# Global attention: scaled, negated scores out of PSUM with their minimum, exponential in place, copy between the heads

## The diff under test

The maximum and its scaling become one instruction that writes the scores, scaled by a negated root, to SBUF and keeps their minimum; it waits for the SBUF slot. The exponential works there in place with scale -1, as in the other shapes. The roots are negated after their reciprocal. The next scores wait for that instruction rather than for the exponential. In the wide shape VectorE's copy of head 0 stands between the two heads' instructions.

```diff
                 def scores(t):
                     s = pairs[t]
                     if shape.wide and t:
-                        pe.wait_ge(p_exp, exped + 2 * t)
+                        pe.wait_ge(p_max, scored + 2 * t)
...
                     act.wait_ge(p_max, base + 2 * t + h + 1)
-                    if shape.wide and 2 * t + h > 2:
-                        act.wait_ge(p_turned, turned + 2 * t + h - 2)
...
-                    if shape.wide:
-                        act.activation(out, scores_of(shape, t, h)[0:s.M, 0:s.n], ACT.Exp, bias=top,
-                                       scale=root_of(t, h)[0:s.M], accum_out=total).then_inc(p_exp, 1)
-                    else:
-                        act.activation(out, out, ACT.Exp, bias=top, scale=-1.0, accum_out=total).then_inc(p_exp, 1)
+                    act.activation(out, out, ACT.Exp, bias=top, scale=-1.0, accum_out=total).then_inc(p_exp, 1)
...
                     if shape.wide:
-                        ve.tensor_reduce(top, scores, AX.X, ALU.max, negate=True)
-                        settle()
-                        ve.tensor_tensor(top, top, root_of(t, h)[0:s.M], ALU.mult).then_inc(p_max, 1)
+                        if 2 * t + h > 2:
+                            ve.wait_ge(p_turned, turned + 2 * t + h - 2)
+                        ve.tensor_tensor_reduce(slot_of(shape, t, h)[0:s.M, 0:s.n], scores,
+                                                nought[0:s.M].to_broadcast([s.M, s.n]), root_of(t, h)[0:s.M], 3.0e38,
+                                                ALU.add, ALU.min, top).then_inc(p_max, 1)
                         return
...
                 for t in range(len(pairs)):
-                    if t + 1 < len(pairs):
+                    if shape.wide:
+                        if t + 1 < len(pairs):
+                            first(t + 1, 0)
+                        keep(t)
+                        if t + 1 < len(pairs):
+                            first(t + 1, 1)
+                    elif t + 1 < len(pairs):
                         for h in range(2):
                             first(t + 1, h)
                     if later is not None and t == 1:
                         later()
                     invert(t)
-                    keep(t)
+                    if not shape.wide:
+                        keep(t)
...
                         ve.reciprocal(q_root[:, 0:24], q_root[:, 0:24])
+                        settle()
+                        ve.tensor_scalar(q_root[:, 0:24], q_root[:, 0:24], -1.0, None, ALU.mult)
...
                             ve.reciprocal(q_root[:, 24:34], q_root[:, 24:34])
+                            settle()
+                            ve.tensor_scalar(q_root[:, 24:34], q_root[:, 24:34], -1.0, None, ALU.mult)
```

More of the change, by code:

```diff
@@ L295, in build @@
         q_root = sb("q_root", [P, 2 * 17])
+        nought = sb("nought", [P, 1])
         ps = ctx.enter_context(nc.psum_tensor("ps", [P, 2 * N_ACC, BANK], F32))
@@ L2062, in _ @@
             ve.memset(q_root[:, :], 1.0)
+            ve.memset(nought[:, :], 0.0)
             ve.memset(aux[:, 1, SEQ:], 0.0)
```

## The program it belongs to

```python
# q (B, L, 8, 64), k and v (B, L, 2, 64), L = 528; q and k rms-normed, rotated
s = einsum('bqhd,bkhd->bhqk', q, k) * 64 ** -0.5
p = softmax(s, axis=-1)
o = einsum('bhqk,bkhd->bqhd', p, v)
```

## The kernel as it stood

| what | before |
|---|---|
| median of the runs | 3877.36 us |
| profiled execution, its time / its span | 3877.08 us / 3875.5 us |
| TensorE, VectorE, ScalarE, GpSimd busy | 94%, 46%, 28%, 34% |
| mean granted TensorE clock (share of full speed) | 0.976 |
| second layer's global attention, stretch 3255 to 3345 us: TensorE / VectorE / ScalarE busy | 72.26 / 50.31 / 45.03 us of 90 |
| maximum (L1756), 128x528, mean | 703 ns |
| scaling of the maximum (L1758), 128x1, mean | 160 ns |
| exponential (L1242), 128x528, and its accumulator read, mean | 791 ns, 191 ns |
| VectorE's copy (L1783) / ScalarE's copy (L1253), 128x640, mean | 804 / 704 ns |

### Its profile

How to read it: one execution, slowest core, us unless ns; L and a number is a source line. 1 busy time by engine, 2 the same in 40 slices (tenths; PEclk the granted TensorE clock), 3 DMA queues, 4 the chain that set the end, 5 groups by cost and what they waited for, 6 DMA issues and landing times.

```text
span 3875.5 us, 70561 instructions
## 1 busy us (share of the span) xinstructions
PE 3643.5 (94%) x27376; PEld 3249.6 (84%) x27376; DVE 1770.3 (46%) x2800; ACT 1067.2 (28%) x1622; POOL 1316.6 (34%) x568
## 2 busy tenths in 40 slices
PE   7898998999799999999899999999999999999998
PEld 5676776333599998989699999999999898899998
DVE  5546446111442475333565335433573435474246
ACT  4233222011321224333432122222233333432122
POOL 2332342233243441314044444344422222144443
PEclk9999998999899999999999999999999999999999
DMA  3221225898222221312022222222222221122222
GB/s 108 71 81 55 75 90 199 319 352 316 100 91 89 91 89 39 94 60 88 7 87 87 95 85 96 78 93 87 92 67 63 79 69 61 34 87 88 93 88 92
DMA packets 104092, 390.71 MB, mean 101 GB/s; under 512 B 23008, under 2 KB 23136, under 8 KB 91488
## 3 DMA queue, kind: packets, MB, share of 16 engines
q1 hardware_dynamic: 86048, 369.20, 28.5%
q10 hardware_dynamic: 4032, 10.40, 0.8%
q0 software_dynamic: 13824, 8.44, 0.7%
HBM read 438.28 MB, written 16.78 MB: 117 GB/s over the span
## 4 chain that ended last, share of the span: by engine, by line
PE 79%; issue 11%; DVE 4%; POOL 2%; DVEq 1%; DMA 1%; ACT 1%; POOLq 0%; SPq 0%; ACTq 0%
PE ps L610 64%; PE ps L931 4%; PE ps L941 2%; PE ps L729 2%; PE ps L716 2%; POOL w_lo L2534 2%; PE ps L742 2%; DVEq L1562 1%; PE ps L923 1%; DVE weigh L1756 1%; PE ps L642 0%; DMA e_w_lo<-in_wexp,cs 0%; PE ps L746 0%; DVE kb L1656 0%; DVE t L1790 0%
## 5 line engine op out<-in xcount | busy, mean ns | idle before, releaser
L2534 POOL TENSOR_TENSOR w_lo<-raw,w_hi 128x1024 fp32r<-128x1024 f32 (+1 forms) x466 | 1219.1, 2616 | 2275.6 <-ACT w_hi L1166 2275.5
L1166 ACT ACTIVATE w_hi<-raw 128x1024 fp32r<-128x1024 f32 (+1 forms) x466 | 514.6, 1104 | 1981.0 <-PE ps L610 1955.8
L610 PE MATMUL ps<-h_hi,w_hi 128*128 128x264 f32 (+1 forms) x4656 | 1022.6, 296 | 33.4 <-ACT aux L1183 9.1
L610 PE MATMUL ps<-h_lo,w_hi 128*128 128x264 f32 (+1 forms) x4656 | 1015.1, 294 | 0.0
L610 PE MATMUL ps<-h_hi,w_lo 128*128 128x264 f32 (+1 forms) x4656 | 1013.8, 294 | 0.0
L610 PEld LDWEIGHTS ps<-h_hi,w_hi 128*128 128x128 f32 x4656 | 743.0, 190 | 55.3 <-issue 10.0
L610 PEld LDWEIGHTS ps<-h_hi,w_lo 128*128 128x128 f32 x4656 | 739.1, 190 | 14.2
L610 PEld LDWEIGHTS ps<-h_lo,w_hi 128*128 128x128 f32 x4656 | 738.9, 190 | 14.0 <-issue 0.5
L610 PE MATMUL ps<-hid_hi,w_hi 128*128 128x264 f32 (+2 forms) x2376 | 542.9, 298 | 16.8 <-POOL w_lo L2534 12.1
L610 PE MATMUL ps<-hid_hi,w_lo 128*128 128x264 f32 (+2 forms) x2376 | 540.3, 298 | 0.0
L610 PE MATMUL ps<-hid_lo,w_hi 128*128 128x264 f32 (+2 forms) x2376 | 538.6, 297 | 0.0
(11 more groups left out here) (362 smaller groups left out, 3559.9 us busy)
## 6 DMA issues: line engine op xcount, KB each, us to landing
raw<-in_w SPq DMA_DIRECT2D x402, 512.0 KB, 3.5
raw<-in_w SPq DMA_DIRECT2D x64, 704.0 KB, 4.0
e_hid_hi<-in_wexp SPq DMA_DIRECT2D x24, 1024.0 KB, 6.0
e_hid_lo<-in_wexp SPq DMA_DIRECT2D x24, 1024.0 KB, 10.2
merged<-in_wexp SPq DMA_DIRECT2D x16, 1024.0 KB, 6.2
e_h_lo<-in_wexp SPq DMA_DIRECT2D x16, 1024.0 KB
e_h_hi<-in_wexp SPq DMA_DIRECT2D x16, 1024.0 KB, 7.2
aux<-in_tab ACTq DMA_DIRECT2D x16, 408.0 KB, 3.8
```

The source lines that it names most:

```text
L610: ins = pe.matmul(ps[:, 2 * b + bank, 0:m], u, v[:, at:at + m], start=(k == 0 and i == 0), stop=(k == last and i == 2))
L1166: act.activation(w_hi[:, slot, 0:width * P], raw[:, slot, 0:width * P], ACT.Copy).then_inc(hi_done, 1)
L2534: pool.tensor_tensor(w_lo[:, slot, cols], raw[:, slot, cols], w_hi[:, slot, cols].bitcast(F32), ALU.subtract).then_inc(lo_done, 1)
```

## A guess before measuring

It took a loop from VectorE's copy through ScalarE's copy to the next turn as bound, about 4.2 us a pair. Gaining 10.8 us, losing 2 and under 1, netted about 8: 3869 us, range 3861 to 3878.

## Measured

The edit saved 0.8% of the run time.

The changed kernel takes 3848.4 us (median of 4 runs, 3847.43 to 3850.27), the kernel before 3878.09 us (median of 4 runs, 3871.45 to 3890.48): ratio 0.992, 95% interval 0.9903 to 0.9936. The profiled executions differ by 3875.5 - 3846.6 = 28.9 us.

A forecast was written before the change was run, and what follows sets the result against it.

The forecast's parts named there:

- the weighing of a finished chunk: At a pair closing a query chunk, spread and 0.69 us weighting delay VectorE: 5.6 us, 0.25 worse, eight times, 2 us lost.
- The order brings the gain: In global attention, VectorE's work stays about the same; putting its copy ahead of head 1's maximum brings the gain.
- The new instruction at 0.72 to 0.77 us and 0.08 for its read: On VectorE, scaling and finding the minimum over 528 columns, plus accumulator read, replaces 0.70 + 0.16 us.
- the loop of copy, new instruction, exponential, ScalarE's copy and next turn: In an ordinary pair, 0.80, 0.83, 0.88, 0.70, 0.77 and semaphores near 0.2 us: about 4.2 us, the new bound.
- 4.12 for it without its wait: TensorE's need for an ordinary pair once its 0.52 us wait for VectorE's copy goes: 4.64 - 0.52 us.
- 10.8 for ordinary pairs: Ordinary pairs of the two later layers' global attention gain 0.45 us each, over 24 pairs.
- under 1 for the negation: Negating the roots, with its settling, costs under 1 us.

## Looking back

### Why the prediction was wrong

The direction was right, and half of the mechanism: TensorE does stop waiting for VectorE's copy of head 0. The size was 3.7 times too small, and the order, to which the prediction gave the gain, brings none by itself that is clear of the noise. Two steps of the sum failed: the opening of each attention was not in it at all, and gained 10.2 us; and the weighing of a finished chunk was to lose 2 us, and gained 5.6.

Main cause of the measured 29.7 us: before, each pair's length was set by a chain through VectorE (both maxima with their scaling, then the copy of head 0, then the turn, then the next scores), 4.64 us; after, TensorE has no wait in an ordinary pair, and its own work, 4.04 us, is the length. In the first three intervals the same waits were longer, and went too. The two attention stretches went from 177.1 to 150.6 us, which is 26.5 of the 28.9 us between the two profiled executions.

Point by point:

- "The order brings the gain." Half right. With the order changed alone the kernel was not faster (ratio 1.0002, interval 0.9989 to 1.0015), since the next scores then waited 0.68 us for head 1's exponential. With all but the order the attention stretches gained 6.7 us, with the order alone 2.2, with both 26.5: 17.6 us more than the sum. The partner is the new instruction with the early release of the scores' PSUM, on which the prediction spent no word: with the order alone an ordinary pair took 4.79 us, with the new instruction added but the scores still waiting for the exponential 4.42 (the kernel 3865.8 us), with the early release 4.04.
- The new instruction at 0.72 to 0.77 us and 0.08 for its read: right (759 and 83 ns). But instructions were added end to end, 0.83 us each. In the trace the copy starts 0.70 us after the new instruction, and the next such instruction 0.74 us after the copy. So the loop of copy, new instruction, exponential, ScalarE's copy and next turn, reckoned at 4.2 us, was shorter: from VectorE's copy to the end of ScalarE's 2.97 us (3278.43 to 3281.40), and the turn behind it began only at 3281.67, when TensorE was ready. The bound of an ordinary pair is TensorE (4.04 us, where the prediction had 4.12 for it without its wait), and the pair gained 0.60 us and not 0.45.
- The weighing of a finished chunk was to lose 0.25 us eight times, 2 us in all. This step failed: it gained 0.94 us (5.34 to 4.40). The prediction added spread and weighting whole to a loop that it took to have no slack. In the trace the new instruction behind the weighting starts about 0.8 us later than in the pair ahead, and as the copy had been ready 0.54 us before TensorE wanted it, the interval grew by 0.36 us only, and the one behind it by 0.27. There are also three such intervals between scores in a layer, not four: 6 x 0.94 = 5.6 us gained in place of 2 lost.
- The opening was not in the sum at all: this is the larger failure. The first three intervals of each layer went from 15.45 and 16.18 to 10.73 and 10.74 us, 10.2 us in all. Before, the second scores waited 2.11 us for an exponential, and in step 1 the copy stood behind the rotation and packing of the last queries, so that the turn waited 2.63 us for it in the first layer. The first interval gave 2.5 of the 10.2 us; it stays short (2.81 us) when the copy's old place is put back, so the new instruction and its early release make it. The other two gave 7.7 us. With the old order put back in the first two steps only, the kernel took 3860.31 us, 11.9 more, of which a part is TensorE at half clock.

The sum nearly closes: about 8 us were forecast (10.8 for ordinary pairs, 2 lost at the weighing, under 1 for the negation) and 26.5 measured in the stretches. Of the difference 10.2 us are the opening and 7.6 the weighing intervals. The twenty other intervals gained 9.8 us against the 10.8 forecast, near by luck: fewer than the 24 that were counted, most by more than was forecast. About 1 us more was gained behind the last scores. The first negation of the roots does not show: from the sum of the keys' squares to the first mark both kernels take 34.1 us in the first layer (1807.5 to 1841.6 and 1809.5 to 1843.6); the second stands inside the opening. The last 2.4 us lie in stretches of the same work and were not explained.

The granted clock has a part in the opening. In the kernel before, the second layer's scores after the 2.11 us wait took 2.30 us, at a granted clock of 0.53 (half, 1.2 GHz); in the first layer the same scores after the same wait took 1.26 us, at 1.00 (2.4 GHz). The two openings differ by 0.73 us, so about that much of the 10.2 us is clock. After the change neither opening fell. The Trainium skill, in "TensorE: Matmul & The Clock Gate", Part 1 (the HAM clock gate), says that TensorE's clock is at half by default and after idling. It says there, of the start of a kernel, that the number of matmuls at the lower clock varies from run to run. The second layer's 0.53 behind a wait agrees with the first; that the same wait is followed by half clock in one layer and not in the other is what this trace shows.

### What to carry to other kernels

When a matmul stream is held up by a chain on another engine, list all that the next matmul waits for (here the copied buffer and the released PSUM), because moving one alone only brings up the other: the copy moved alone gave 2.2 us, the new instruction with the earlier release 6.7, both together 26.5. Take handoffs on one engine from the distance of starts in the trace, not from the sum of durations, and ask of every extra piece whether it lands on slack. And cost the first steps of a loop by themselves: work that runs once in them (here 2 us of VectorE) can stand ahead of what the steady loop needs.

### What the runs showed of the hardware that was not expected

- The instruction that scales and finds the minimum takes 759 ns on 128 x 528 out of PSUM and its accumulator read 83 ns, but a copy that does not need its result starts 0.70 us after it. The old maximum with its settling and product held the copy longer: with the order changed alone it started 0.86 us after the maximum.
- Waits of about 2 us in TensorE's opening were followed by half clock in some layers and not in others of the same execution. Behind a 1.74 us wait, with the next scores held back for the exponential again, the first layer fell (granted clock 0.51; its second and third intervals took 5.72 and 6.32 us) and the second did not (4.42 and 4.42 us). Behind the 2.11 us wait of the kernel before, and of the kernel with the order changed alone, one layer of four fell. So the length of the wait alone does not tell.
